# Layer 1 of a two-layer trunk: the latents' query projection laid between the tiles of the prompts' attention

### What is the reference?

```
q, k, v = split(h @ w_in)              # 16 query heads, 2 key/value heads, head width 64
latents only: q, k = apply_rope(q), apply_rope(k)
prompts:  p = softmax([q k^T / 8, sink]);  o = p[..., :-1] v      # all 256 keys of the own prompt
latents:  the same over keys within 128 tokens, and 512 context keys
x = x + gate * (o @ w_out)
```

### Which lines change?

Steps 2 and 3 become one. The two key tiles and the values are done first, with the first key tile's swap now ahead of the values. Then a new function, `prompt_attention`, runs the 16 tiles of the prompts' attention, and behind tile t come the 8 projection matmuls of latent query tile t (turn t+2), the swap of the tile before, ScalarE's copy, and VectorE's three instructions. Projections use bank 6 alone and swaps bank 7 alone; scores use banks 0 to 3; the accumulators are banks 4 and 5 for every unit. A tile is now one prompt with its 256 keys, not 128 keys of both prompts: the same counts and sizes of matmuls, four score matmuls and four value matmuls a tile. VectorE copies each accumulator whole (128x512, two copies a unit) to one pair of buffers; ScalarE adds the sink inside two 64-partition Ln, reading these buffers, and then does one 128x512 Exp; VectorE scales in two 64-partition multiplications. There is one buffer pair `ot` and one `rt` in place of two each, and 4 buffers for exponentials in place of 6. `wdn0` and `wdn1` are freed earlier, `wino` and `h1s` later.

```diff
+        def prompt_attention(units, bufs, fill, lag=2):
...
+            for u, un in enumerate(units):
+                un["acc"] = [hold(4 + half, readers=1, told=False) for half in range(2)]
+                for ti in range(2):
+                    tiles.append((u, ti, hold(2 * ti, wide=True)))
...
+            def pa_tensor():
+                for t, (u, ti, h) in enumerate(tiles):
...
+                    room(h)
+                    for kt in range(2):
+                        for (half, k_, q_, c0, c1) in un["tiles"][kt][1]:
+                            if c0 == ti * SEQ:
+                                ins = T.matmul(banks[h.b + half][:, kt * SEQ:kt * SEQ + SEQ], k_, q_, start=True, stop=True)
+                    ins.then_inc(h.full, 1)
+                    fill[0](t)
+                    if t >= lag:
+                        pa_pv(t - lag)
...
+            def pa_fin(u):
+                un = units[u]
+                for a_ in un["acc"]:
+                    A.wait_ge(a_.empty, a_.done)
+                if u >= 1:
+                    A.wait_ge(hp_fin.sem, base_fin + u)
+                for half in range(2):
+                    lo, hi, s_ = 64 * half, 64 - 64 * half, un["sink"][half]
+                    A.activation(rt[0][lo:lo + 64, :], ot[half][hi:hi + 64, :], AF.Ln, bias=esink[hi:hi + 64, s_:s_ + 1]).then_inc(own_act.sem, own_act.one())
+                A.wait_ge(own_act.sem, own_act.n)
+                A.activation(rt[0][:], rt[0][:], AF.Exp, scale=-1.0).then_inc(hp_rl.sem, hp_rl.one())
+
+            def pa_scalar():
+                for t in range(n + lag + 2):
+                    if t < n:
+                        u, ti, h = tiles[t]
+                        A.wait_ge(h.full, h.at)
+                        if t >= npt:
+                            A.wait_ge(hp_pv.sem, base_pv + t - npt + 1)
+                        A.activation(pt[t % npt][:], ps[:, h.b:h.b + 2, :], AF.Exp, scale=units[u]["scale"]).then_inc(h.empty, 1)
+                    if t <= n:
+                        fill[1](t)
+                    q = t - lag - 1
+                    if q >= 0 and q < n and tiles[q][1] == 1:
+                        pa_fin(tiles[q][0])
+
+            def pa_vector():
+                for t in range(n + lag + 2):
+                    if t <= n:
+                        fill[2](t)
+                    q = t - lag
+                    if 0 <= q < n and tiles[q][1] == 1:
+                        u = tiles[q][0]
+                        V.wait_ge(hp_pv.sem, base_pv + q + 1)
+                        if u >= 1:
+                            V.wait_ge(hp_fin.sem, base_fin + u)
+                        for half, a_ in enumerate(units[u]["acc"]):
+                            V.tensor_copy(ot[half][:], banks[a_.b]).then_inc(a_.empty, 1)
+                    q = t - lag - 1
+                    if 0 <= q < n and tiles[q][1] == 1:
+                        pa_scale(tiles[q][0])
+
+            def pa_scale(u):
+                un = units[u]
+                V.wait_ge(hp_rl.sem, base_rl + u + 1)
+                V.wait_ge(un["acc"][1].empty, un["acc"][1].done)
+                V.tensor_tensor(un["out"][0:64], ot[0][0:64, :], rt[0][0:64, :], ALU.mult)
+                V.tensor_tensor(un["out"][64:128], ot[1][64:128, :], rt[0][64:128, :], ALU.mult).then_inc(hp_fin.sem, hp_fin.one())
...
+            turns.append(Turn(hold(ring() if i < 2 else 6)))
...
+                turns[i].hp = hold(7)
...
+        s1_lin(0)
+        s1_lin(1)
+        s1_swap(0)
+        s1_values()
+        s1_swap(1)
...
+        def q_pe(t):
+            if t < 16:
+                s1_lin(t + 2)
+            if t >= 1:
+                s1_swap(t + 1)
+
+        def q_act(t):
+            if t < 16:
+                s1_gain(t + 2)
+
+        def q_dve(t):
+            if t >= 1:
+                s1_turn(t + 1)
...
-        pair_attention(units, True)
+        pp = [mem.alloc("pp%d" % i, [2, TP], BF16) for i in range(4)]
+        rp = mem.alloc("rp0", [TP], F32)
+        prompt_attention(units, (pp, ct[2:4], [rp], ["pp%d" % i for i in range(4)] + ["rp0"]), (q_pe, q_act, q_dve))
```

More of the change, by code:

```diff
@@ L769, in build_program, with buffers @@
         mem.free("hTp", "cqp", "ckvp", "kpep")
[L778 to L783, removed]
+        def buffers(w, npt, rt=None):
+            pt = [mem.alloc("pt%d" % i, [2, w], BF16) for i in range(npt)]
+            ot = [mem.alloc("ot%d" % i, [w], F32) for i in range(2)]
+            names = ["pt%d" % i for i in range(npt)] + ["ot0", "ot1"]
+            if rt is None:
+                rt = [mem.alloc("rt%d" % i, [w], F32) for i in range(2)]
+                names += ["rt0", "rt1"]
+            return pt, ot, rt, names
@@ L784, in pair_attention @@
+        def pair_attention(units, recip_act, lag=2, fill=None, npt=6, beside=None, rt=None, pad=0, late=None, slots=2, bufs=None):
+            pt, ot, rt, names = bufs or buffers(units[0]["w"] + pad, npt, rt)
             if late is not None:
@@ L980, in pair_attention @@
             at_vector()
-            mem.free(*["pt%d" % i for i in range(npt)], "ot0", "ot1", *(["rt0", "rt1"] if own_rt else []))
+            mem.free(*names)
         def full_pv(ntiles, vs, w):
@@ L994, in prompt_units @@
                       for half in range(2) for s_ in range(2) for kt in range(2)]
-                units.append(dict(scale=scale, w=TP, tiles=tiles, pv=pv, out=out(m), ready=ready(m), sink=sink(m)))
+                units.append(dict(scale=scale, w=TP, tiles=tiles, pv=pv, out=out(m), ready=ready(m), sink=sink(m), v=lambda t, half, m=m: v(m, t, half)))
             return units
@@ L1883, in build_program @@
         tiles += [(128 * m, Q1OFF + a, b - a, QcS[:, m, a:b]) for m in range(8) for a, b in qcs]
-        sv, nsv = [], 0
+        sv = []
         for i in range(len(tiles)):
-            turns.append(Turn(hold(ring())))
+            turns.append(Turn(hold(ring() if i < 2 else 6)))
             if i == 1:
                 sv = [hold(ring()), hold(ring())]
[L1889 to L1896, removed]
-                for kc in range(8):
[L1898 to L1913, removed]
@@ new lines, in build_program, with s1_lin @@
+            if i < 2:
+                turns[i].hp = hold(ring())
+            else:
+                turns[i].hp = hold(7)
+        def s1_lin(i):
+            c0, o, n, out = tiles[i]
+            t = turns[i]
+            room(t.h)
+            for kc in range(8):
+                if i < 2:
+                    T.wait_ge(n_out.sem, c1[min(i, 1)]["norm"].out0 + kc + 1)
+                ins = T.matmul(banks[t.h.b][:, 0:n], wino[:, kc, c0:c0 + 128], h1s[:, kc, o:o + n], start=(kc == 0), stop=(kc == 7))
+            ins.then_inc(t.h.full, 1)
@@ L1918, in s1_swap @@
             swap_pe(turns[i], tiles[i][2])
[L1920 to L1949, removed]
```

82 lines of the change are left out of this document (74 added, 8 removed).

### What does the profiler show before the change?

One profiled execution on the slowest core, in us unless ns is written; L12 is line 12 of the kernel. 1 busy time (PEld: TensorE's weight loads), 2 busy tenths in 40 slices (PEclk: granted clock), 3 DMA queues, 4 the chain that ended last, 5 costly groups with the idle time before them and its releaser, 6 DMA issues.

```text
span 1360.9 us, 24932 instructions; the slowest of 8 cores (1353.5 to 1360.9 us)
## 1 busy us (share of the span) xinstructions
PE 1169.6 (86%) x7479; PEld 655.6 (48%) x7479; DVE 728.4 (54%) x1284; ACT 772.8 (57%) x1302; POOL 118.1 (9%) x187
## 2 busy tenths in 40 slices
PE   2677777689989999899999999988578999898995
PEld 1333344235545555445555555546344554547852
DVE  0368455572463333476666621267766888436732
ACT  2466557659989999564344311264676676434421
POOL 1040000030000000000000000100001122101100
PEclk8777888789999999999999999989798999999998
DMA  9991302245533743344333063550112555808901
GB/s 181 194 187 56 79 16 83 73 96 94 93 64 63 129 80 58 49 89 79 61 63 63 17 121 61 87 109 1 23 22 47 94 94 94 144 1 179 150 15 63
DMA packets 31852, 111.25 MB, mean 82 GB/s; under 512 B 5104, under 2 KB 8592, under 8 KB 30448
## 3 DMA queue, kind: packets, MB, share of 16 engines
q0 software_dynamic: 22752, 86.29, 37.9%
q1 hardware_dynamic: 8976, 23.35, 5.5%
HBM read 188.44 MB, written 5.83 MB: 143 GB/s over the span
## 4 chain that ended last, share of the span: by engine, by line
PE 71%; DVE 13%; issue 7%; ACT 5%; DMA 3%; DVEq 0%; POOL 0%; ACTq 0%; POOLq 0%
PE ps L1660 18%; PE ps L1736 12%; PE ps L825 9%; PE ps L841 9%; PE ps L2035 5%; PE ps L1167 4%; PE ps L1078 3%; DMA wkv<-w_kv 3%; PE ps L621 2%; PE ps L1837 1%; PE ps L450 1%; ACT pt L877 1%; DVE ot L915 1%; ACT sqr L443 1%; DVE ot L956 1%
## 5 line engine op out<-in xcount | busy, mean ns | idle before, releaser
L877 ACT ACTIVATE pt<-ps 128x772 bf16<-128x772 f32 (+7 forms) x496 | 335.4, 763 | 60.1 <-PE ps L841 57.9
L1660 PE MATMUL ps<-h2s,wup 128*128 128x387 bf16 (+3 forms) x1408 | 199.0, 301 | 5.5 <-DMA wup<-w_up_r 2.6
L1660 PEld LDWEIGHTS ps<-h2s,wup 128*128 128x128 bf16 x1408 | 136.8, 97 | 66.7 <-issue 7.7
L1673 ACT ACTIVATE ct<-ps,consts 128x386 f32<-128x386 f32 (+2 forms) x110 | 71.2, 648 | 138.0 <-PE ps L1660 99.8
L1698 DVE SCALAR_TENSOR_TENSOR ct<-ps,consts,ct 128x256 f32<-128x256 f32 (+3 forms) x110 | 64.9, 590 | 72.2 <-ACT ct L1673 72.1
L1736 PE MATMUL ps<-actT,wdn 128*128 128x386 bf16 (+1 forms) x528 | 99.3, 343 | 0.0
L915 DVE COPY ot<-ps 128x394 f32<-128x394 f32 x32 | 16.7, 563 | 146.6 <-PE ps L825 146.6
L443 ACT ACTIVATE sqr<-xTs 128x386 bf16<-128x386 f32 (+2 forms) x56 | 28.3, 510 | 113.9 <-DVE xTs L1049 113.9
L2035 PE MATMUL ps<-h2p,wup 128*128 128x512 bf16 x352 | 89.5, 382 | 3.9 <-DVE ct L2057 3.5
L1049 DVE SCALAR_TENSOR_TENSOR xTs<-ps,mod,xTs 128x386 f32<-128x386 f32 (+2 forms) x56 | 33.4, 599 | 107.7 <-PE ps L1736 83.4
L825 PE MATMUL ps<-pt,Va 128*128 128x386 bf16 (+1 forms) x320 | 79.9, 332 | 10.2 <-DVE ot L915 9.1
(11 more groups left out here) (265 smaller groups left out, 2007.6 us busy)
## 6 DMA issues: line engine op xcount, KB each, us to landing
wup<-w_up_r POOLq DMA_DIRECT2D x66, 512.0 KB, 5.3
wa<-w_mod POOLq DMA_DIRECT2D x36, 512.0 KB, 6.6
wdn<-w_down_r POOLq DMA_DIRECT2D x8, 704.0 KB, 7.4
wdx<-w_down_r POOLq DMA_DIRECT2D x8, 704.0 KB, 14.2
wm<-w_mod POOLq DMA_DIRECT2D x8, 512.0 KB, 15.3
woute<-w_out_e POOLq DMA_DIRECT2D x2, 2048.0 KB, 23.8
xTs<-xc SPq DMA_DIRECT2D x2, 1544.0 KB, 26.1
wino<-w_in_o POOLq DMA_DIRECT2D x1, 2560.0 KB, 19.1
```

The costliest lines, as they stand in the source:

```text
L877: A.activation(pt[t % npt][:nk, :, a:b], ps[:nk, h.b:h.b + 2, a:b], AF.Exp, scale=un["scale"]).then_inc(h.empty, 1)
L1660: ins = T.matmul(banks[h.b][:, 0:c1 - c0], wup[q % 4][:, kc, w0:w0 + 128], U["h"][:, kc, c0:c1], start=(kc == 0), stop=(kc == 7))
L1673: A.activation(ct[i % 4][:, 0:v1 - v0], banks[hg.b][:, s_:s_ + v1 - v0], AF.Identity, bias=cb[:, jj:jj + 1], scale=cw[:, jj, 1:2]).then_in ...
```

### How fast was the old version?

| | |
|---|---|
| median of 3 runs | 1361.17 us (1360.04 to 1362.06) |
| profiled execution, its own time | 1361.93 us |
| its span, first to last instruction, slowest core (core 4) | 1360.9 us |
| spans of the 8 cores | 1353.5 to 1360.9 us |
| busy: PE, DVE, ACT, POOL | 86%, 54%, 57%, 9% of the span |
| mean granted TensorE clock, core 4 | 0.937 of full |
| the chain that ended last, shares of the span | PE 71%, DVE 13%, no wait that the profile shows 7%, ACT 5%, DMA 3% |

### What was expected?

VectorE was taken to hold the chain in the two stages; merged units of 6.4 us bring the next first exp 5.6 us earlier. 1361.93 profiled less 5.6 is 1356.3, less 0.76 to the median 1355.6 us; range 1348.5 to 1361.8.

### Did it help?

New time over old: 0.9965, so close to no change.

The changed kernel takes 1355.94 us (median of 6 runs, 1354.05 to 1357.14), and the kernel before, on the same chip, 1360.57 (6 runs, 1359.07 to 1362.06): a ratio of 0.9965, 95% interval 0.9954 to 0.9976, which is 3.3 to 6.3 us faster. The profiled execution took 1357.14 us (span 1356.1), 4.79 less than the profiled one of before. Over the whole span little moves: TensorE is 86% busy, VectorE 53%, ScalarE 58%, TensorE's mean clock is 0.938.

A forecast was written before the change was run, and what follows sets the result against it.

The forecast's parts named there:

- Place and size: End of the merged stage: first exp of the latents' attention at 972.8 instead of 978.4, a gain of 5.6 us.
- VectorE's terms: VectorE's work per merged unit: two turns 2.64, copy pair 1.32 and two scales 1.43 with gaps, 5.4 us in all.
- The rival that VectorE alone sets the pace: Merged stage: reciprocal's chain covered, 5.4 us a unit, 7 us more gain, 1348.6 us; chance 0.10.
- The chain: From copies' end through ScalarE's two Lns and Exp back to VectorE's scale: 2.33 us a unit.
- The wait: VectorE ahead of each unit's first scale: idle 1.0 us, 2.33 less the 1.32 covered by a turn; unit 6.4 us.
- Value matmuls wait for the copies, then have until 6.4: TensorE, next unit's value matmuls: wait 1.3 us for the copies, then have until 6.4 us, so they don't get in first.
- Bank 6: TensorE's projection, gain and swap lap: swap ends at 6.4 us, its turn starts at 7.7, 1.3 us to spare.
- Start and end: First copies at about 926, seven units of 6.4 less 1.3 to 969.4, then a 3.4 us tail to 972.8.
- half the stage at the low clock: Part of a slower rival: TensorE's clock at 0.50 for half the merged stage gives 1364.6 us.
- Clock: TensorE's clock: 1.00 from 925 to 965, and the same loss of about 1.8 us behind the gap, so no change.
- The clock rival: Merged stage: TensorE's clock falls to 0.50, 8.8 us of TensorE a unit, +11 us, 1372.5 us; chance 0.08.
- Overlap on ScalarE: ScalarE's Ln pair: no overlap taken, 1.40 us; with the skill's overlap 0.09 shorter, the result 0.6 us faster.

The follow-up runs named there:

- the seventh kernel: Changed kernel with scales behind the second turn and a unit's value matmuls issued together behind that turn's swap: 1349.88 us, 0.9863 of the kernel before.
- the tenth kernel: Changed kernel with scales behind the second turn and value matmuls in pairs, run once more: 1348.41 us, 0.9911 of the kernel before.
- the first experiment: Changed kernel with a unit's scales moved behind the second turn, right before the next unit's copies: 1356.23 us, 0.9958 of the kernel before.
- the third kernel: Changed kernel with the accumulators emptied as before, in four pieces from PSUM, one Ln and one scale: 1362.14 us, 1.0011 of the kernel before.
- the second kernel: Changed kernel with the latents' turns not interleaved but ahead of the prompts' attention as before: 1372.58 us, 1.0082 of the kernel before.

### Why the prediction came out as it did

- **Place and size.** The first exp was forecast at 972.8 and came at 973.76, of which 0.55 us was there ahead of the stage (its first projection at 910.00 where it was 909.45). The stage itself gained 4.63 + 0.55 = 5.2 us of the 5.6 forecast, the program 4.6 in the medians.
- **VectorE's terms.** The copy pair, extrapolated as 1.29, is 1.28. Two scales and their gap are 1.42 against 1.43. The sum of 5.4 is 5.3 in the seventh kernel (5.51 with 0.21 of waits). The rival that VectorE alone sets the pace was priced at 5.4 a unit and 1348.6; the tenth kernel, where it does, has 5.58 and 1348.41. That the total fits so closely is in part luck: the stage is 5.3 us shorter than in the changed kernel, and not 7.
- **The chain, a term mis-sized.** From the copies' end (945.72 + 1.28 = 947.00) to the scale (949.51) it is 2.51 us, not 2.33: 0.15 to ScalarE, 1.46 for the two Lns, 0.10, 0.63, 0.17 back. I had 0.10, 1.40, 0.09, 0.63, 0.11. Each Ln with a bias took 0.73 us, where I carried over 0.69 from one that reads PSUM on 128 partitions.
- **The wait, the other mis-sized term.** 1.31 us and not 1.0, since the chain is longer and the turn covers only 1.20 of it: the turn overlaps the end of the copies (946.92 against 947.00). The unit is then 1.28 + 2.51 + 1.42 + 1.20 = 6.41; the chain's 0.18 more is offset mainly by 0.12 less for the second turn, also 1.20 to the next copies. The 6.4 is right partly by two errors that cancel.
- **"Value matmuls wait for the copies, then have until 6.4", the step that failed as reasoning.** It looked at these matmuls alone. On TensorE's queue the next scores, projection and swap stand behind them; that makes a cycle of its own. It didn't show in the time, since it has 1.3 us to spare in the changed kernel. It did show as soon as I built on it: with that step corrected, the first experiment's 5.3 to 5.6 would not have been expected. It measured 6.69.
- **Bank 6.** The lap reckoned with, behind the gain that follows the Lns, was to have 1.3 us of spare and has 1.06: its swap ends 6.55 us after the copies' start, not 6.4 (952.27), and its turn starts at 7.61, not 7.7 (953.33). 0.86 us of extra work a unit there left the unit as it was.
- **Start and end.** First copies 926.0 with the 0.55 taken off, as forecast. The last interval (5.28 against 5.1) and the tail (3.52 against 3.4) took 0.3 us of the gain. One price of a rival was added up wrongly: by the terms shown, half the stage at the low clock is +8.5 - 5.6 = +2.9, which is 1364.1 and not 1364.6.
- **Clock.** 1.00 in the stage, and the loss behind the gap unchanged in effect. The clock rival wasn't realised here, but in the third kernel it was in part, with waits of up to 2.46 us for the accumulators where this one has 1.39; it cost 4.1 us there. The Trainium skill (TensorE: Matmul & The Clock Gate, A second HAM failure mode: psum-queue depth-cycling) describes a clock that swings where TensorE idles shortly between groups; the changed kernel's trace, with 1.39 us at each unit, speaks against it (1.00 from 925 to 965), the third kernel's agrees (0.87 in that stretch, between 1.00 and 0.50).
- **Overlap on ScalarE.** The two 64-partition Lns took 1.46 us, twice 0.73. The Trainium skill (ScalarE: Activation LUTs, What ACT_TABLE_LOAD costs) has back-to-back ACTIVATEs overlap by about 93 ns; this trace doesn't agree for this pair, and the choice to go by the rows was the better one. It does agree where both instructions work on all 128 partitions: the reciprocal's Exp ends at 948.71 + 0.63 = 949.34 and the next exp has started at 949.25.

Open is why the attention stage behind varies by up to 2.7 us between executions, where the 3.6 us behind the first exp of the second kernel went, and why the tenth gains 1.6 us more in the ratios than in its stage.

### What carries over to other kernels?

Where an edit moves work out of one cycle, reckon the other cycles again with that work in its new place, above all those through a single-buffered resource: here moving the scales out of the reciprocal's cycle put them into the accumulators', either of two moves alone gained nothing, and both together 7 us. Put the consumer of a cross-engine chain behind all independent work of its queue, and on TensorE's queue put nothing that waits for an accumulator ahead of what another engine needs. A chain of waits that runs through an engine is a candidate and not a verdict: load it with a little extra work and see whether the period moves.

### What did the runs show of the hardware?

- Two instructions in a row on all 128 partitions overlap a little: two 0.69 us copies on VectorE take 1.28, and ScalarE's Exp and the exp behind it overlap by 0.09. Two on one half of the partitions and then the other don't: ScalarE's Lns take 1.46 us for the pair of 0.73 each, VectorE's scales are 0.68 us long and 0.70 apart (949.51, 950.21). Whether it is the number of partitions or the change of half, no run here separates.
- A hand-over from VectorE to ScalarE was 0.15 us, and back 0.17, where the rows of before had 0.10 and 0.11.
- TensorE's granted clock fell with waits of 2.46 us and less in the third kernel (0.87 over 40 us) and stayed at 1.00 with one wait of 1.39 us a unit in the changed kernel and of 1.79 in the first (both from 925 to 964). In the tenth it fell between 958 and 960, with waits of 1.41 us ahead of 957.67 and 1.42 ahead of 959.76. So in these runs the longest wait alone doesn't tell whether it falls.
